# Other homes for the scratch of w_out, a last block turned by token tile, and steps of the expert choice moved back

## The diff under test

The sums of weights and of tokens that `w_out` needs move out of slots 4 and 5, to the first 4,096 columns of `qkv`, to `small_mem` and to a part of `mixT`. So the fills of slots 4 and 5 are issued in the middle of `w_out`, once unit 3 is done, and GpSimd's copies of x into `x_rows`, which use the same columns of `qkv`, wait for the last `p5`. The last block of x is turned by token tile: VectorE scales one tile, ScalarE the other. In the expert choice the step `shifted` and the pair weights come later, the subtraction of `2 * T` from `rank` goes into `slot_id`, the first group of VectorE's loop is unrolled, and TensorE waits for one scaled pair of columns at a time where it waited for two.

```diff
         sum_of = [[part(qkv_flat, (8 + 2 * w) * KH * P + n * KH // 2 * P, KH // 2, P) for n in range(4)] for w in (0, 1)]
-        out_s1, out_s2, out_s4 = (part(qkv_flat, (8 + n) * KH * P, KH, P) for n in range(3))
-        out_s3 = part(qkv_flat, 7 * KH * P, KH, P)
-        out_w1, out_w2 = (part(qkv_flat, (5 + n) * KH * P, 2, BLK) for n in range(2))
+        br_w1, br_w2 = (part(qkv_flat, (5 + n) * KH * P, 2, BLK) for n in range(2))
+        out_w1, out_w2 = (part(qkv_flat, n * KH * P, 2, BLK) for n in range(2))
+        out_s1, out_s2 = (part(qkv_flat, (2 + n) * KH * P, KH, P) for n in range(2))
+        out_s3 = part(small_mem, 4 * KH * P, KH, P)
+        out_s4 = mixT[:, 0:KH, P:T]
         branch = [part(small_mem, n * 2 * PAIR * BLK, TT, PAIR, BLK) for n in range(2)]
...
         g_final_sb = part(small_mem, 2304, D)
-        x2T = [part(small_mem, 2304 + n * 4 * T, 4, T) for n in range(2)]
+        x2T = [part(small_mem, 2048 + n * 4 * T, 4, T) for n in range(2)]
         routing = part(small_mem, 4352, 768)
...
                 if n == RING:
+                    sp.wait_ge(*done_when[3, "p3", 1])
+                    fill_first(0)
+                    fill_first(1)
                     sp.wait_ge(mix_turned, 2 * OUT_BLOCKS)
...
                 load(n % RING, TURN_OUT + n // RING, [w_out_d[n // CHUNKS, n % CHUNKS, h] for h in range(2)])
-            sp.wait_ge(*done_when[LAST, "p3", CHUNKS - 1])
-            sp.wait_ge(out_mixed, len(mixes))
-            fill_first(0)
-            fill_first(1)
             for n in range(MORE, MOE_RING):
...
                 pool.memset(inv_freq[:, i:i + 1], float(f))
-            pool.iota(slot_id[:], [[1, SLOTS]], base=0, channel_multiplier=0,
+            pool.iota(slot_id[:], [[1, SLOTS]], base=2 * T, channel_multiplier=0,
                       allow_small_or_imprecise_dtypes=True)
...
             for n, (t, b) in enumerate(((0, 0), (1, 0), (0, 1), (1, 1), (0, 3), (1, 3), (1, 2), (0, 2))):
+                if n == 0:
+                    pool.wait_ge(*done_when[LAST, "p5", CHUNKS - 1])
+                    pool.wait_ge(out_mixed, len(mixes))
                 pool.wait_ge(x_added, OUT_BLOCKS if n < OUT_BLOCKS else n + 1)
...
                                        x2T[turn % 2][:, k - 4 * n, t * P:(t + 1) * P],
-                                       w_route[:, k], start=(turn == 0 and k == 4 * n),
-                                       stop=(turn == OUT_BLOCKS - 1 and k == 4 * n + 3))
-                return mm
+                                       w_route[:, k], start=(turn == 0 and k == 4 * n), stop=False)
 
...
                     sum1, sum2, sum3, sum4 = out_s1, out_s2, out_s3, out_s4
+                w1, w2 = (br_w1, br_w2) if u < LAST - 1 else (out_w1, out_w2)
                 a, b, mix = {"p1": (a11, quarter(s, 0, 0), None), "p2": (a12, quarter(s, 1, 0), None),
                              "p3": (sum4, quarter(s, 1, 1), None), "p4": (a22, quarter(s, 0, 1), "t4"),
-                             "p5": (sum1, out_w1, "t1"), "p6": (sum2, out_w2, "t2"),
+                             "p5": (sum1, w1, "t1"), "p6": (sum2, w2, "t2"),
                              "p7": (sum3, quarter(s, 0, 1), "t3")}[p]
...
                         route_block(2, 3)
-            pe.wait_ge(x_added, 2 * OUT_BLOCKS)
-            for h in range(2):
-                turn_x2(2, h, x2_banks[3][h])
-            route_block(3, 2).then_inc(logits_made, 1)
+            for t in (1, 0):
+                pe.wait_ge(x_added, 2 * OUT_BLOCKS - t)
+                for k in range(4):
+                    mm = pe.transpose(bank[x2_banks[3][t]][:, k * P:(k + 1) * P],
+                                      x_cols[:, t, 2, k * P:(k + 1) * P], ident[:])
+                mm.then_inc(turned, 1)
+            for t in (1, 0):
+                if t:
+                    pe.wait_ge(x2_scaled, 1)
+                for k in range(4):
+                    if t == 0:
+                        pe.wait_ge(turned_act, 4 * (OUT_BLOCKS - 1) + k + 1)
+                    mm = pe.matmul(bank[(7, 5)[t]][:, 0:NG + NE], x2T[1][:, k, t * P:(t + 1) * P],
+                                   w_route[:, 8 + k], start=False, stop=(k == 3))
+            mm.then_inc(logits_made, 1)
 
...
                     half, w = n // SIDE, 1 - n // 2 % 2
-                    if w:
-                        pe.wait_ge(xg_made, 2 * (half + 1))
-                    else:
+                    if not w:
                         for q in range(2, SIDE) if half == 0 else range(SIDE, RUN):
...
                         k = RUN // 2 * half + kk
+                        if w and kk % 2 == 0:
+                            pe.wait_ge(xg_made, k // 2 + 1)
                         for j in range(SIDE):
...
             act.sem_inc(squared, 1)
-            copy_x2(3, 2)
+            act.wait_ge(turned, 2 * OUT_BLOCKS)
+            for k in range(4):
+                act.activation(x2T[1][:, k, 0:P], bank[x2_banks[3][0]][:, k * P:(k + 1) * P], ACT.Copy,
+                               scale=g_moe_sb[:, 8 + k:9 + k]).then_inc(turned_act, 1)
 
...
                 b11, b21, b12, b22 = quarter(s, 0, 0), quarter(s, 1, 0), quarter(s, 0, 1), quarter(s, 1, 1)
+                w1, w2 = (br_w1, br_w2) if u < LAST - 1 else (out_w1, out_w2)
                 if t == "t3":
...
                         dve.wait_ge(*done_when[older[0], "p6", older[1]])
-                    dve.tensor_tensor(out_w2, b12, b11, ALU.add).then_inc(out_mixed, 1)
+                    dve.tensor_tensor(w2, b12, b11, ALU.add).then_inc(out_mixed, 1)
                     dve.drain()
...
                         dve.wait_ge(*done_when[older[0], "p5", older[1]])
-                    dve.tensor_tensor(out_w1, b22, out_w2, ALU.subtract).then_inc(out_mixed, 1)
+                    dve.tensor_tensor(w1, b22, w2, ALU.subtract).then_inc(out_mixed, 1)
                 if t == "t4":
                     dve.wait_ge(*done_when[u, "p7", c])
-                    dve.tensor_tensor(b12, out_w2, b21, ALU.subtract).then_inc(out_mixed, 1)
+                    dve.tensor_tensor(b12, w2, b21, ALU.subtract).then_inc(out_mixed, 1)
 
...
             dve.wait_ge(route_in, 16 * 6)
+            dve.wait_ge(turned, 2 * OUT_BLOCKS - 1)
+            dve.tensor_tensor(x2T[1][:, :, P:T], bank[x2_banks[3][1]][:].rearrange("p (k s) -> p k s", k=4),
+                              g_moe_sb[:, 8:12].unsqueeze(2).broadcast_to([P, 4, P]), ALU.mult).then_inc(x2_scaled, 1)
             dve.wait_ge(squared, 2)
...
             not_first_max(is_other, logits[:, :, 0:NG], best[:, :, 0:1], NG)
-            dve.tensor_tensor(shifted[:, :, 0:NG], logits[:, :, 0:NG], bc(best[:, :, 0:1], NG),
-                              ALU.subtract).then_inc(route_shifted, 1)
-
             for t in range(TT):
...
             dve.drain()
+            dve.tensor_tensor(shifted[:, :, 0:NG], logits[:, :, 0:NG], bc(best[:, :, 0:1], NG),
+                              ALU.subtract).then_inc(route_shifted, 1)
             for t in range(TT):
...
             dve.drain()
-
-            dve.wait_ge(route_exped, 2)
-            dve.scalar_tensor_tensor(out=pair_w[:, :, 1:2], in0=shifted[:, :, NG:NG + 1], scalar=1.0,
-                                     in1=pair_w[:, :, 0:1], op0=ALU.add, op1=ALU.mult)
-            dve.drain()
-            dve.reciprocal(pair_w[:, :, 2:3], pair_w[:, :, 1:2])
-            dve.drain().then_inc(first_weighed, 1)
 
...
             dve.drain().then_inc(count_made, 1)
-            dve.tensor_scalar(rank, rank, -float(2 * T), None, ALU.add)
-            dve.drain()
-
-            def experts(m, g, last=False):
+
+            def weigh():
+
+                dve.wait_ge(route_exped, 2)
+                dve.scalar_tensor_tensor(out=pair_w[:, :, 1:2], in0=shifted[:, :, NG:NG + 1], scalar=1.0,
+                                         in1=pair_w[:, :, 0:1], op0=ALU.add, op1=ALU.mult)
+                dve.drain()
+                dve.reciprocal(pair_w[:, :, 2:3], pair_w[:, :, 1:2])
+                dve.drain().then_inc(first_weighed, 1)
+
+            def experts(m, g, first=False, last=False):
 
...
                 dve.drain().then_inc(picks_made, 1)
+                if first:
+                    weigh()
                 for q in range(KH):
...
 
-            with dve.Fori(0, GROUPS - 1) as g:
+            experts(0, 0, first=True)
+            with dve.Fori(1, GROUPS - 1) as g:
                 experts(g, g)
...
             dve.wait_ge(passes_made, 1)

```

More of the change, by code:

```diff
@@ L257, in decoder_block @@
         turned_act = sem("turned_act")
+        x2_scaled = sem("x2_scaled")
         proj_act = sem("proj_act")
```

## The program it belongs to

```python
x = x + mixed @ w_out[l]                                    # 256x2048 @ 2048x2048
hn = rms_norm(x, g_moe[l]).reshape(t_tok, d)
group_probs = softmax((hn @ w_group[l]) + b_group[l])       # 4 groups
g_val, g_idx = lax.top_k(group_probs, 1)
e_logits = ((hn @ w_router[l]) + b_router[l]).reshape(t_tok, 4, 8)
e_sel = jnp.take_along_axis(e_logits, g_idx[:, :, None], axis=1)[:, 0]
e_val, e_idx = lax.top_k(e_sel, 2)
e_w = jax.nn.softmax(e_val, axis=-1) * g_val
combine = ...                                               # 256x32, two weights in each row
for e in range(32):
    y_e = (silu(hn @ w_up_gate[l, e]) * (hn @ w_up[l, e])) @ w_down[l, e]
    acc = acc + combine[:, e:e + 1] * y_e
out = rms_norm(x + acc, g_final)
```

## The kernel as it stood

| | |
|---|---|
| median of 3 runs | 1700.55 us |
| the profiled execution, its time and its span | 1701.0 us, 1699.3 us |
| PE busy | 1295.0 us (76%) |
| DVE busy | 583.6 us (34%) |
| ACT busy | 221.8 us (13%) |
| POOL busy | 59.7 us (4%) |
| chain that ended last | PE 55%, DMA 38% |
| read from HBM | 523.77 MB |

### Its profile

How to read it: one execution, slowest core, us unless ns; L and a number is a source line. 1 busy time by engine, 2 the same in 40 slices (tenths; PEclk the granted TensorE clock), 3 DMA queues, 4 the chain that set the end, 5 groups by cost and what they waited for, 6 DMA issues and landing times.

```text
span 1699.3 us, 15824 instructions
## 1 busy us (share of the span) xinstructions
PE 1295.0 (76%) x5806; PEld 559.1 (33%) x5806; DVE 583.6 (34%) x930; ACT 221.8 (13%) x466; POOL 59.7 (4%) x108
## 2 busy tenths in 40 slices
PE   8999999999999999987474584564665644854745
PEld 4444444445444444443131131131221311311311
DVE  6655445676686776741020020010200200200203
ACT  2000000334243200120010010010100100100101
POOL 0012000001010000110000000000000000000000
PEclk9999999999999999998787797797787877977977
DMA  8555442533345547469999999999999999999996
GB/s 305 195 159 194 164 182 74 217 115 141 147 149 156 179 160 247 149 261 381 429 426 428 427 430 427 429 427 429 428 428 430 426 430 427 429 428 427 429 426 256
DMA packets 63709, 526.48 MB, mean 310 GB/s; under 512 B 5536, under 2 KB 5872, under 8 KB 37680
## 3 DMA queue, kind: packets, MB, share of 16 engines
q1 hardware_dynamic: 62656, 524.31, 76.2%
q0 software_dynamic: 416, 1.38, 0.3%
q10 hardware_dynamic: 592, 0.21, 0.1%
HBM read 523.77 MB, written 2.10 MB: 309 GB/s over the span
## 4 chain that ended last, share of the span: by engine, by line
PE 55%; DMA 38%; DVE 2%; SPq 2%; issue 1%; DVEq 1%; ACT 0%; ACTq 0%
DMA ring<-in_w_up_gate 25%; PE bank L720 14%; DMA ring<-in_w_down 13%; PE bank L818 11%; PE bank L861 11%; PE bank L1022 8%; PE bank L1040 4%; PE bank L694 2%; SPq L456 1%; PE bank L1001 1%; PE bank L761 1%; PE bank L980 1%; DMA x_tok<-in_x 0%; PE bank L655 0%; PE bank L971 0%
## 5 line engine op out<-in xcount | busy, mean ns | idle before, releaser
L1022 PE MATMUL bank<-ring,hT 128*32 128x512 f32 x960 | 132.9, 716 | 107.9 <-DMA ring<-in_w_up_gate 107.9
L1022 PE MATMUL bank<-qkv,hT 128*32 128x512 f32 x480 | 123.1, 671 | 88.1 <-DMA gates<-in_w_up 82.6
L1846 DVE TENSOR_TENSOR small_mem<-small_mem,bank 128x512 f32<-128x512 f32 x8 | 5.5, 688 | 406.2 <-ACT small_mem L1245 406.2
L1040 PE MATMUL bank<-qkv,small_mem 128*32 128x512 f32 x256 | 73.9, 742 | 66.8 <-DMA gates<-in_w_down 66.8
L1022 PE MATMUL bank<-gates,hT 128*32 128x512 f32 x480 | 123.0, 672 | 0.0
L1040 PE MATMUL bank<-ring,small_mem 128*32 128x512 f32 x448 | 64.9, 744 | 71.7 <-DMA ring<-in_w_down 71.7
L818 PE MATMUL bank<-ring,hT 128*128 128x512 f32 x256 | 118.6, 596 | 0.0
L861 PE MATMUL bank<-ring,qkv 128*128 128x512 f32 x224 | 102.7, 600 | 3.2 <-DVE ring L1606 2.8
L1850 DVE COPY hT<-bank 128x512 f32<-128x512 f32 x14 | 9.0, 686 | 266.1 <-PE bank L1040 266.1
L1022 PEld LDWEIGHTS bank<-ring,hT 128*32 128x32 f32 x960 | 34.0, 129 | 201.8 <-issue 112.5
L1022 PEld LDWEIGHTS bank<-qkv,hT 128*32 128x32 f32 x480 | 34.1, 122 | 164.4 <-issue 163.7
(11 more groups left out here) (302 smaller groups left out, 1582.9 us busy)
## 6 DMA issues: line engine op xcount, KB each, us to landing
ring<-in_w_up_gate SPq DMA_DIRECT2D x62, 2048.0 KB, 21.7
qkv<-in_w_up SPq DMA_DIRECT2D x32, 2048.0 KB, 15.2
gates<-in_w_up SPq DMA_DIRECT2D x30, 2048.0 KB, 23.9
ring<-in_w_down SPq DMA_DIRECT2D x30, 2048.0 KB, 20.3
ring<-in_w_in SPq DMA_DIRECT2D x48, 1024.0 KB, 7.1
ring<-in_w_gate SPq DMA_DIRECT2D x32, 1024.0 KB, 7.2
qkv<-in_w_down SPq DMA_DIRECT2D x16, 2048.0 KB, 17.3
gates<-in_w_down SPq DMA_DIRECT2D x16, 2048.0 KB, 25.9
```

Of the source, the lines that this page charges most:

```text
L1022: mm = pe.matmul(bank[w][c, :], xgT[:, k, c], weights[j][:, kk], start=(k == 0), stop=(k == KD - 1), tile_position=(0, j * SLOTS))
L1040: mm = pe.matmul(bank[4 + b][c, :], actT[:, f, c], weights[j][:, f % 2 * OUT_BLOCKS + b], start=(f == 0), stop=(f == FF // P - 1), tile_po ...
```

## A guess before measuring

The experts' weight stream, DMA 0.99 busy at 420 GB/s, sets the end, which moves with its last restart. Terms shortening the path there sum to 2.4 us, plus 0.3 us for copies: 2.7 us, giving 1697.8 us, range 1694.0 to 1701.2 us.

## Measured

New time over old: 0.9986, so close to no change.

The kernel after took 1698.70 us (median of 22 runs, 1697.04 to 1700.21), beside 1701.01 us for the kernel before in the same sessions (22 runs, 1698.5 to 1701.84): 2.3 us or 0.14% less, ratio 0.9986 with a 95% interval of 0.998 to 0.9992. The profiled execution took 1697.47 us with a span of 1695.8 us, where that of before had 1699.3 us. These two spans differ by 3.5 us, more than the medians do, so the traces have to be compared stage by stage.

The account below looks back on a forecast made before the run.

Parts of the forecast that it names:

- Filling two slots inside w_out brings nothing: Slots 4 and 5 filled during w_out: no gain by itself, as the same eight slots are full when the stream restarts.
- The ranks are read at once, a subtraction and a loop's entry are gone: Expert choice, rank counts to first pick: 0.45 us from reading ranks sooner, 0.6 us from dropping subtraction and loop entry.
- TensorE's wait for the second scaled pair of gathered columns: Before the first expert products: TensorE's 0.52 us of waiting for the second scaled pair goes.
- The turn of the last block by token tile: Before the logits: they follow the norm without 0.91 us of waiting for routing products; VectorE's chain then binds, 0.85 us less.
- GpSimd's copies no longer beside VectorE's mixes: In w_out: copies put after the last p5 no longer run beside VectorE's mixes, an estimated gain of 0.3 us.
- The rival, a clock that stays low into the first expert products: First expert products: 3.65 us doubles, other gains partly lost, about 1702.5 us; no own chance, slower by over 0.2% had 0.09.

## Looking back

### Why the prediction was right, and where two of its terms were not

The forecast was 1697.8 us with a range of 1694.0 to 1701.2 us, a gain of 2.7 us; the kernel took 1698.70 us, a gain of 2.3 us beside the 1701.01 us that the kernel before took in the same sessions. The main cause of the gain is that the weight stream, which sets the end, restarts earlier, because VectorE and TensorE get from the last block of x to the first expert products in less time. With the new turn and the new order of the expert choice alone, and neither the early fills nor the delayed copies, the kernel took 1698.66 us beside 1701.17 us, 2.5 us less. A second trace of the unchanged kernel, in which TensorE's clock was full in the last routing products and in the first expert products, as in the trace of the changed one, gives the account: from the first issue of w_out's weights to the first fill past the eight slots 160.61 us before and 158.24 us after, 2.37 us less. From that fill to the end it is 925.31 us before and 925.85 us after, so 0.54 us of it is lost again in this pair of traces, for a reason that stays open. Against the first trace of the unchanged kernel the restart is 3.33 us earlier and 2.88 us are left at the end. So single traces give 1.83 or 2.88 us where the medians give 2.31 us, and the terms below are sizes to some tenths.

- **Filling two slots inside w_out brings nothing: right.** The forecast said that the same eight slots are full at the restart either way. With these two fills put back to the end of w_out and all else changed, the kernel took 1698.70 us, as the changed one (to within 1.5 us); with the new homes, early fills and delayed copies alone it gained 0.86 us, and with the copies' wait alone 0.84 us, both within the noise. Their traces have the same 0.78 or 0.79 us less ahead of the last add to x; behind it they differ from those of the unchanged kernel only by what TensorE's clock did, so nothing is left for the fills. With the late fills the slots were full about 1 us before the restart; on a path shorter by more than that the early fills would count.
- **The ranks are read at once, a subtraction and a loop's entry are gone: 1.05 us forecast, right.** From the end of the rank counts to the first pick passed 1.62 us in the second trace of the unchanged kernel and 0.54 us after the change: 1.08 us, the largest term. It is read from the rows; no run had these steps apart.
- **TensorE's wait for the second scaled pair of gathered columns, 0.52 us: right.** The wait is gone. From the start of the gathers to the first expert products it is 3.72 us after; the unchanged kernel had 4.30 us with the same 3.78 us for the gathers, and 4.15 us in the trace where the clock rose within them (3.63 us). That is 0.58 us at the same clock and 0.43 us against the second trace.
- **The turn of the last block by token tile, 0.85 us: wrong, it is 0.08 us where the clock is full.** This is the step that failed. The forecast read a wait of 0.91 us for the routing products off one trace and took it for the kernel's structure. In that execution TensorE's clock fell to 1.2 GHz within those products, which took 2.97 us. With the clock full they took 1.98 us and the logits began 4.66 us after the last add to x, with the old turn, in the same unchanged kernel; after the change it is 4.58 us. VectorE's norm, which the logits need too, ends last in both. The changed kernel with the old turn took 1698.94 us, 0.24 us above the changed one and within the noise, with the logits 4.65 us after the add. Over all traces the logits began 4.65 to 5.45 us after the add with the old turn (five traces, mean 4.84 us) and 4.58 or 4.59 us with the new one (three traces). In the changed kernel the routing products end over 1 us before the logits begin, so the new turn should also take an early fall of the clock off the path; no trace of it had such a fall, so this is not shown.
- **GpSimd's copies no longer beside VectorE's mixes, an estimate of 0.3 us: the mechanism right, the size wrong, it is 0.78 us.** The sums of weights that VectorE makes for TensorE (mixes), with both operands in SBUF, fell from 1.9 to 2.1 us down to 1.2 us. The wait of 0.43 us that TensorE showed for them was not the whole cost: the stretch of w_out up to the last add to x took 141.04 us in each of the three traces with the copies at their old place and 140.25 or 140.26 us in each of the five with the copies late.
- **The rival, a clock that stays low into the first expert products: did not decide.** It happens in part, in kernels of either kind: these products took 3.64 us in the changed kernel, 4.33 us with the fills late, 4.35 us with the new homes alone and 4.02 us with the old turn. It cost up to 0.7 us in the traces, not the 3.65 us that were put on it.

Against the second trace of the unchanged kernel the terms are 0.78, 0.08, 1.08 and 0.43 us, 2.37 us in all. The forecast came out well partly by luck: 0.77 us too much in one term stood against 0.48 us too little in another.

### What to carry to other kernels

When a stream that saturates DMA sets the end and its buffers are all full before it restarts, count only the time at which the first buffer comes free; moving loads into earlier idle time gains nothing there, as long as the last buffer is full before the first is freed; look how much time lies between the two. Read a wait of under a microsecond on TensorE together with the granted clock of that stretch, and take a second trace before a term of the sum is made of it. Ask of a change also whether it takes work off the path that the clock can stretch, as its gain is then larger in some executions than in others. Look at what VectorE does while GpSimd copies: a copy of no urgency can lengthen sums that TensorE waits for.

### What the runs showed of the hardware

The places at which TensorE's clock falls and rises around these short pieces of work differ from trace to trace of kernels whose work there is the same. The last routing products took 2.97, 2.30 or 1.98 us and the first expert products 3.64 to 4.35 us, each with the same instructions; together this moves the restart of the stream by up to 1 us (20.53 and 19.57 us from the last add to the restart in two traces of the same kernel). After the pauses of the expert choice TensorE began the gathers at 1.2 GHz in all eight traces (a granted clock of 0.50), they took 3.55 to 3.78 us, and the clock was back at 2.4 GHz before they ended, in the wait behind them, or within the first expert products. The Trainium skill, page "TensorE: Matmul & The Clock Gate", section "What's actually happening", says that the point of the transition to the full clock varies between runs of the same kernel. The two traces of the unchanged kernel agree: from 768 to 770 us the granted clock was 0.50 in one and 0.64 in the other.

A VectorE sum of two SBUF operands (128x1024, f32) took 1.2 us alone and 1.9 to 2.1 us beside a GpSimd copy from SBUF to SBUF, while an add with one operand in PSUM (128x512, f32) kept its 0.64 us beside such copies.
